# A hybrid decoder step on one core: row loads asked for one tile at a time, a new order of sums and scales at the end, value products in alternating column halves

## The chip, the cores and the metric

The kernel runs on one core of a Trainium2 chip (trn2). The metric is the device time of one execution in microseconds; lower is better. Three runs of the kernel before took 809.4, 810.62 and 812.31 us, so the median is 810.62 us.

## The reference

One step of a one-layer hybrid decoder, in float32, for a prompt of 512 tokens and 8 sample sequences of 8 tokens (576 tokens of width 1024 in all). All weights are shared by both groups. Cut to what matters here:

```
def layer(x):                                     # x: (576, 1024)
    P = [x_prev ; x] @ W_in                       # one projection for both head groups
    att = attention(q, k, v)                      # 8 query heads, 2 kv heads of 64, window 128;
                                                  # a sample sees 128 cached keys and its own 8
    rw  = rwkv7(...)                              # 8 heads of 64, delta-rule matrix state
    x1  = layer_norm(ALPHA * x + [att ; rw] @ W_o)
    probs = softmax(x1 @ W_router)                # 16 experts in 4 groups
    best group, then the best 2 experts in it     # gates: their probs, normalised
    h   = silu(x1 @ W_gate[e]) * (x1 @ W_up[e])   # per chosen expert, width 512
    y   = sum over the 2 experts of gate * (h @ W_down[e])
    return layer_norm(ALPHA * x1 + y)
```

The sample group's attention output is, for each of the 8 sequences and each kv head, probabilities times 128 cached value rows plus probabilities times the new value rows.

## The kernel before, in words

The five engines run written-out programs that meet at semaphores. SyncE (SP) issues most loads and stores, ScalarE (ACT) some stores, GpSimd (POOL) the indirect transfers (gathers and scatters of rows by index). Every engine takes its own program strictly in the order in which it is written, so whatever stands behind a wait waits too.

**Attention.** The projection runs over 20 column tiles (`project`, lines 752 to 768). Between tiles TensorE does a step of attention: `scores`, `p_turn` (transposes of the probabilities) and `pv` (lines 843 to 859), the value products. Steps 0 to 7 are the prompt's, step 8 is the samples'. `pv(8)` comes right after the last column tile: for each of 2 kv heads (the output's partitions 0 to 63 or 64 to 127, that is the left or right half of the array's columns) and each of 8 sequences one product with 128 cached rows (L856) and one with the 64 new rows (L857), both of 32 columns, accumulated in PSUM bank 5. A float32 product leaves two records in the trace. Behind them stand `head_sum(6)` (L870, L872), whose sum VectorE inverts (L1825), and the first transposes of the rwkv part (L921).

**Experts.** Tokens are sorted into 12 blocks of 128 slots (`NBLK` is 12); a block's lanes of 32 rows belong to one, two or three parts of experts (`LANES`). For block b TensorE runs gate and up products (`into_ff`, L1303), transposes of the hidden rows (`turn_h`, L1312) and the down product (`down`, L1326). ScalarE takes silu, half the copies and the store of a block's result (`y_copy`, lines 1655 to 1663), VectorE the product with up and the other half of the copies (`h_mul`, L2228; `y_copy`, L2234). Each of gate, up and down has three places in SBUF for weights; the weights of expert x go to place x % 3 when the expert three before has been used for the last time. SP's loop over b (lines 559 to 573) issues them: `load_mix(x)` gate and up, `load_down(x)` down. So the final but one down weights (x = 14) are issued at b = 9 and the last (x = 15) at b = 10.

**The end.** While block 10 and block 11 still run, the tokens' final rows are built from the blocks' results. Results of blocks 0 to 8 are stored to `expert_rows`, those of 9 to 11 to `late_rows`. There are seven row tiles: five of tokens in order (0 to 4, the last of 64 rows), `MID` (5) of 128 rows that need late results, and `TOP` (6) with the rows of block 11, which takes its results straight from PSUM.
- SP loads the token rows into `XB[0..4]` (L564) and the two norm rows, gain and bias, spread over 128 partitions (L566), into places that the last uses of gate weights set free, so behind a wait for the gate product of block 10.
- POOL gathers each token's two expert results into `YA[i]`, `YB[i]` (`gather_early`, L651), behind waits for gate and up of block 10 and for the stores of blocks 0 to 8; tiles 3 and 4 wait for the gathers of tiles 0 and 1. Then the rows of `MID`, and, when block 10's result is stored, three gathers from `late_rows` (`YO` for `TOP`, and `MID`'s two).
- VectorE: `sum_rows(i)` adds gated results to the rows (L2238, L2239). ScalarE: `spread(i)` takes mean and variance (L1612 to L1615). VectorE: `scale_rows(i)` normalises (L2278 to L2280), and SP stores tiles 0 to 4 (`store_rows`, L578). For `TOP`: `top_base` (L2299), then `top_rows` (L2307 to L2310, L2251 to L2254), whose statistics VectorE takes itself. POOL scatters `TOP` and `MID` into the output when all row stores have landed (L690).

The order of VectorE's program at the end is written out by hand (lines 2326 to 2343), and so is ScalarE's (lines 1672 to 1689):

```
# VectorE before
h_mul(10); xg_copy(11); y_copy(9); sum_rows(0); sum_rows(1); scale_rows(0); sum_rows(2); y_copy(10)
scale_rows(1); sum_rows(3); h_mul(11); sum_rows(4); scale_rows(2..4); top_base(); sum_rows(MID)
top_rows(); scale_rows(MID)
# ScalarE before
silu(10); xg_copy(11); h_copy(10); y_copy(9); spread(0); silu(11); spread(1); y_copy(10)
spread(2); spread(3); h_copy(11); spread(4); spread(MID); root("ln2", TOP); last copy and store
```

TensorE's order at the end: gate 11, down 10, up 11, `turn_h(11)`, down 11.

Of the kernel before, what the change touches and what calls it, by code (L numbers as in the profile page):

```python
# [15 lines left out]
P = 128  # L16
# [3 lines left out]
NS = 64  # L20
NB = 8
# [124 lines left out]
def hymba_step(nc, i_, o_):  # L146

    with ExitStack() as ctx:
# [164 lines left out]
        def trows(i):  # L313
            return P if i < 4 else NS
# [93 lines left out]
        def par_rows(p):  # L408
            return slice(64 * p, 64 * p + 64)
# [30 lines left out]
        def _(sp):  # L440
# [118 lines left out]
            for b in range(NBLK - 1):  # L559
                if b == NBLK - 2:  # L560
                    sp.wait_ge(sem("gate_ps"), b + 1)
                    for i in range(5):
                        r = trows(i)
                        sp.dma_start(XB[i][0:r], x1d[i * P:i * P + r, :]).then_inc(sem("ld_rows2"), 16)  # L564
                    for r_ in range(2):
                        sp.dma_start(ln2[r_], i_[("ln2_g", "ln2_b")[r_]][0:1, :].to_broadcast([P, D])) \  # L566
                          .then_inc(sem("ld_norm"), 16)
                for x in range(PLACES, E):
                    if LAST[x - PLACES] == b:
                        load_mix(x)  # L570
                for x in range(PLACES, E):
                    if LAST[x - PLACES] == b - 1:
                        load_down(x)
# [37 lines left out]
        def _(pool):  # L611
# [61 lines left out]
            pool.wait_ge(sem("up_ps"), NBLK - 1)  # L673
            pool.wait_ge(sem("y_st0"), 16 * ((LATE + 1) // 2))
            pool.wait_ge(sem("y_st1"), 16 * (LATE // 2))
            for i in range(5):
                gather_early(i)
# [16 lines left out]
            pool.wait_ge(sem("y_done"), 6)  # L694
            scatter(TOP, top_i)
            pool.wait_ge(sem("y_done"), 7)
            scatter(MID, list_i[:, 0:1])
# [37 lines left out]
        def _(pe):  # L735
# [107 lines left out]
            def pv(n):  # L843
                pe.wait_ge(sem("pt_act"), n + 1)
                pe.wait_ge(sem("pt_dve"), n + 1)
                if n < 8:
                    for kb in range(2):
                        for kv in range(2):
                            ins = mm(ps[par_rows(kv), 5, 0:256], Vt[:, n // 2 + kb, par_rows(kv)],
                                     PT[:, kb, kv * 256:kv * 256 + 256], start=kb == 0, stop=kb == 1)  # L850
                else:
                    for kv in range(2):
                        r = slice(kv * 64, kv * 64 + 64)
                        for b in range(NB):
                            c = (kv * 2 + b // 4) * P + 32 * (b % 4)
                            mm(ps[r, 5, b * 32:b * 32 + 32], vc[:, b, r], PT[:, 0, c:c + 32], start=True, stop=False)  # L856
                            ins = mm(ps[r, 5, b * 32:b * 32 + 32], Vs[0:NS, r], PT[0:NS, 1, c:c + 32],  # L857
                                     start=False, stop=True)
                ins.then_inc(sem("pv_ps"), 1)
# [524 lines left out]
        def _(act):  # L1384
# [288 lines left out]
            xg_copy(NBLK - 1)  # L1673
            h_copy(NBLK - 2)
            y_copy(NBLK - 3)
            spread(0)
            silu(NBLK - 1)
            spread(1)
            y_copy(NBLK - 2)
            spread(2)  # L1680
            spread(3)
            h_copy(NBLK - 1)
            spread(4)
# [32 lines left out]
        def _(dve):  # L1716
# [539 lines left out]
            def sum_rows(i):  # L2256
                if i < 5:
                    r = trows(i)
                    if i == 0:
                        dve.wait_ge(sem("ld_rows2"), 96)  # L2260
# [67 lines left out]
            y_copy(NBLK - 3)  # L2328
            sum_rows(0)
            sum_rows(1)  # L2330
            scale_rows(0)
            sum_rows(2)
            y_copy(NBLK - 2)
            scale_rows(1)
            sum_rows(3)
            h_mul(NBLK - 1)
            sum_rows(4)
            for i in range(2, 5):
                scale_rows(i)
            top_base()  # L2340
            sum_rows(MID)
            top_rows()
            scale_rows(MID)
# [61 lines left out]
```

## Time and profile before

| | us |
|---|---|
| median of 3 runs (lowest, highest) | 810.62 (809.4, 812.31) |
| the profiled execution | 810.16 |
| its span, first to last instruction | 808.2 |
| TensorE busy | 733.1 (91%) |
| VectorE busy | 348.3 (43%) |
| ScalarE busy | 187.9 (23%) |
| GpSimd busy | 65.5 (8%) |

In the chain that ended last TensorE has 77% of the span, VectorE 13%, transfers 3%, waiting for nothing that is shown 3%, ScalarE 3%, GpSimd 1%. The mean granted TensorE clock is 0.959 of full speed. The transfers moved 164.37 MB in all.

All times are microseconds from the first instruction of the span, so the execution's own time is 1.96 us longer than the span. A matmul's busy time is modelled and neighbours overlap, so the pitch from one start to the next says more than the length of one. Where an instruction waited, the profile names in brackets how long its engine sat idle and what ended it. Two records per float32 product are usual.

### The profile page before, as it was taken

The numbers are of one execution on the slowest core, as the hardware profiler recorded it, in microseconds if no ns is written. First come the engines' busy times: TensorE is split into PE (matmuls) and PEld (weight loads), VectorE is DVE, ScalarE is ACT, GpSimd is POOL, SyncE is SP. The second block draws the span as 40 slices with busy tenths as digits, with TensorE's granted clock in tenths as the row PEclk, the third lists the DMA queues.
The fourth block names the chain that finished last, engine by engine and source line by source line (L and its number), as shares of the span: only waits on it lengthen the run. The fifth ranks groups of instructions, "written<-read, shape, count | busy, mean of one in ns | idle before, by whom it ended". The sixth has DMA issues, their size and how long they took to land.

```text
span 808.2 us, 14866 instructions
## 1 busy us (share of the span) xinstructions
PE 733.1 (91%) x6452; PEld 435.3 (54%) x6452; DVE 348.3 (43%) x677; ACT 187.9 (23%) x418; POOL 65.5 (8%) x76
## 2 busy tenths in 40 slices
PE   6999999999998989887899994899999999999971
PEld 5767676777776777665544554344343333433330
DVE  2000159898756756447674357610111110110296
ACT  2222134335123333350310110101110110111362
POOL 0040000000000000005050000110000000000421
PEclk9999999999979999999999995899999999999986
DMA  5994120100080000000059900999999999999973
GB/s 185 306 341 166 51 78 26 53 1 2 1 249 16 4 3 4 4 3 1 3 135 393 394 32 14 310 406 403 429 422 405 431 426 425 419 430 413 383 249 119
DMA packets 35736, 164.37 MB, mean 203 GB/s; under 512 B 13509, under 2 KB 16069, under 8 KB 29269
## 3 DMA queue, kind: packets, MB, share of 16 engines
q1 hardware_dynamic: 27088, 132.68, 42.7%
q0 software_dynamic: 6192, 22.03, 7.4%
q10 hardware_dynamic: 2388, 8.68, 2.7%
q8 instruction: 52, 0.85, 0.4%
q14 instruction: 16, 0.12, 0.0%
HBM read 142.07 MB, written 21.35 MB: 202 GB/s over the span
## 4 chain that ended last, share of the span: by engine, by line
PE 77%; DVE 13%; DMA 3%; issue 3%; ACT 3%; POOL 1%; POOLq 0%; ACTq 0%; DVEq 0%
PE ps L1303 19%; PE ps L766 19%; PE ps L1174 8%; PE ps L1326 8%; DMA arena<-expert_rows,smalli 2%; PE ps L971 2%; PE ps L1289 1%; PE ps L785 1%; PE ps L956 1%; DVE arena L1907 1%; PE ps L840 1%; PE ps L999 1%; PE ps L991 1%; PE ps L1229 1%; PE ps L870 1%
## 5 line engine op out<-in xcount | busy, mean ns | idle before, releaser
L1303 PE MATMUL ps<-arena 128*32 128x512 f32 (+2 forms) x896 | 169.3, 600 | 1.9 <-ACT arena L1639 1.9
L766 PE MATMUL ps<-arena 128*128 128x256 f32 (+1 forms) x640 | 163.9, 414 | 1.6 <-DVE arena L1725 1.6
L766 PEld LDWEIGHTS ps<-arena 128*128 128x128 f32 x640 | 121.1, 192 | 36.4 <-issue 1.9
L1303 PEld LDWEIGHTS ps<-arena 128*32 128x32 f32 (+2 forms) x896 | 59.5, 130 | 103.1 <-issue 100.8
L1326 PE MATMUL ps<-arena 128*32 128x512 f32 (+2 forms) x448 | 86.6, 598 | 1.8 <-ACT arena L1652 1.8
L2228 DVE TENSOR_TENSOR arena<-arena,ps 128x512 f32<-128x512 f32 x12 | 8.2, 686 | 145.4 <-PE ps L1303 145.4
L1174 PE MATMUL ps<-arena 128*128 128x512 f32 (+1 forms) x160 | 66.4, 618 | 0.0
L1326 PEld LDWEIGHTS ps<-arena 128*32 128x32 f32 (+2 forms) x448 | 29.1, 130 | 51.4 <-issue 49.2
L1174 PEld LDWEIGHTS ps<-arena 128*128 128x128 f32 (+1 forms) x160 | 27.4, 188 | 35.2 <-issue 34.5
L2234 DVE COPY arena<-ps 128x512 f32<-128x512 f32 x11 | 7.6, 691 | 61.8 <-PE ps L1326 61.8
L646 POOL DMA_INDIRECT arena<-x_rows,smalli x12 | 11.4, 948 | 265.9 <-PE ps L1289 183.4
L629 POOL TENSOR_TENSOR arena<-arena 128x512 f32<-128x512 f32 x4 | 4.8, 1194 | 320.1 <-ACT arena L1565 320.1
L1639 ACT ACTIVATE arena<-ps 128x512 f32<-128x512 f32 x12 | 7.2, 597 | 101.1 <-PE ps L1289 101.1
L1531 ACT ACTIVATE arena<-ps 128x256 f32<-128x256 f32 (+1 forms) x44 | 16.5, 375 | 45.1 <-PE ps L956 45.1
L1442 ACT ACTIVATE arena<-arena,att_st 128x256 f32<-128x256 f32 (+1 forms) x36 | 17.7, 493 | 33.6 <-DVE att_st L1782 33.6
L1747 DVE COPY arena<-ps 128x512 f32<-128x512 f32 x1 | 0.7, 693 | 57.2 <-PE ps L794 57.2
L1652 ACT ACTIVATE arena<-ps 128x512 f32<-128x512 f32 x12 | 7.1, 595 | 69.1 <-PE ps L1312 69.1
L971 PE MATMUL ps<-arena 64*64 64x64 f32 x672 | 20.3, 230 | 3.0 <-DVE arena L1930 3.0
L1646 ACT ACTIVATE arena<-ps 128x512 f32<-128x512 f32 x12 | 7.2, 597 | 68.2 <-PE ps L1303 68.2
L991 PE MATMUL ps<-arena 64*64 64x64 f32 x672 | 19.0, 228 | 3.4 <-ACT arena L1531 2.1
L2040 DVE SCALAR_TENSOR_TENSOR arena<-arena,ps 128x1024 f32<-128x1024 f32 x4 | 4.9, 1222 | 32.4 <-PE ps L1174 32.4
L971 PEld LDWEIGHTS ps<-arena 64*64 64x64 f32 x672 | 14.8, 133 | 7.3 <-DVE arena L1930 5.6
(381 smaller groups left out, 998.8 us busy)
## 6 DMA issues: line engine op xcount, KB each, us to landing
arena<-in_w_gate SPq DMA_DIRECT2D x16, 2048.0 KB, 14.1
arena<-in_w_up SPq DMA_DIRECT2D x16, 2048.0 KB, 15.1
arena<-in_w_down SPq DMA_DIRECT2D x16, 2048.0 KB, 15.6
arena<-in_win SPq DMA_DIRECT2D x20, 512.0 KB, 3.6
expert_rows<-arena POOLq DMA_DIRECT2D x15, 512.0 KB, 11.3
expert_rows<-arena ACTq DMA_DIRECT2D x9, 512.0 KB, 10.9
arena<-in_wo SPq DMA_DIRECT2D x1, 4096.0 KB
arena<-in_x_prompt ACTq DMA_DIRECT2D x4, 512.0 KB, 6.7
```

What stands on the lines that cost most here:

```text
L646: pool.indirect_dma_start(out=xg[0:CAP, e % 2, :], out_offset=None, in_=x1d[:, :], in_offset=bass.IndirectOffsetOnAxis(ap=idx_i[0:CAP, e:e ...
L766: ins = mm(ps[:, bank_of[part, ct], 0:n], ring[:, ct % RING, k, :], xT[:, k, lo:lo + n], start=k == 0, stop=k == KT - 1)
L785: ins = mm(ps[:, 3 + 2 * (m % 2) + c, 0:hi - lo], w, src, start=True, stop=True)
L840: ins = pe.transpose(ps[0:kw, 5 + kb, g * P:(g + 1) * P], Sn[:, g, kb * P:kb * P + kw], ident)
L971: ins = mm(ps[par_rows(s % 2), 4 + 2 * g + h, (s // 2) * 64:(s // 2) * 64 + 64], BG[g][par_rows(h), s * P + 64:(s + 1) * P], X[g][par_rows ...
L991: ins = mm(ps[par_rows(h), 4 + 2 * g + s % 2, (s // 2) * 64:(s // 2) * 64 + 64], *((xt, w1) if l < L else (w1, xt)), start=True, stop=True)
L1174: ins = mm(half, m, wo[:, k, h * 512:(h + 1) * 512], start=k == 0, stop=k == KT - 1)
L1303: ins = mm(ps[lo:hi, bank, :], xgT[b % 2][:, k, lo:hi], W[x % PLACES][:, k, :], start=k == 0, stop=k == KT - 1)
L1326: ins = mm(ps[lo:hi, 5 + h, :], hT[b % 2][:, k, lo:hi], WD[x % 3][:, k, h * 512:(h + 1) * 512], start=k == 0, stop=k == FT - 1)
L1442: A(Sn[:, g, :], Sn[:, g, :], ACT.Exp, bias=st[:, 1, g:g + 1], accum_out=st[:, 3, g:g + 1])
L1531: T.up(A(XT[g][:, 0:W], ps[:, bank, 0:W], ACT.Copy), "xt2_ev")
L2228: T.up(TT(hh[0:R_, b % 2, :], sg[0:R_, b % 2, :], ps[0:R_, 3, :], ALU.mult), "h_ready")
```

## The change

Five edits, all of them in the order of things; no arithmetic is added or removed. SP: at b = 10 the row tile 0 is loaded first (with a semaphore of its own), then the down weights of expert 14, the norm rows, the row tiles 1 to 4, and after a wait for the gate product of block 11 the down weights of expert 15. POOL: tile 0's two gathers go ahead of the wait for the up product of block 10, and of the two scatters `MID` goes first. VectorE and ScalarE: a new order of sums, statistics, scales and copies, and `MID` is scaled before `top_rows`. VectorE's first sum waits for tile 0's rows, its second for the tiles 1 to 4. TensorE: the sample's value products run over sequences first, then over the two operands, and over the two kv heads innermost.

```diff
--- before.py
+++ after.py
@@ -559,16 +559,20 @@
             for b in range(NBLK - 1):
                 if b == NBLK - 2:
                     sp.wait_ge(sem("gate_ps"), b + 1)
-                    for i in range(5):
-                        r = trows(i)
-                        sp.dma_start(XB[i][0:r], x1d[i * P:i * P + r, :]).then_inc(sem("ld_rows2"), 16)
+                    sp.dma_start(XB[0], x1d[0:P, :]).then_inc(sem("ld_rows1"), 16)
+                    load_down(E - 2)
                     for r_ in range(2):
                         sp.dma_start(ln2[r_], i_[("ln2_g", "ln2_b")[r_]][0:1, :].to_broadcast([P, D])) \
                           .then_inc(sem("ld_norm"), 16)
+                    for i in range(1, 5):
+                        r = trows(i)
+                        sp.dma_start(XB[i][0:r], x1d[i * P:i * P + r, :]).then_inc(sem("ld_rows2"), 16)
+                    sp.wait_ge(sem("gate_ps"), b + 2)
+                    load_down(E - 1)
                 for x in range(PLACES, E):
                     if LAST[x - PLACES] == b:
                         load_mix(x)
-                for x in range(PLACES, E):
+                for x in range(PLACES, E - 2):
                     if LAST[x - PLACES] == b - 1:
                         load_down(x)
 
@@ -670,10 +674,11 @@
                     by_rows(dst[i][0:r], ysd, early_i[0:r, n, i:i + 1], f"yab{i % 3}")
 
             pool.wait_ge(sem("gate_ps"), NBLK - 1)
-            pool.wait_ge(sem("up_ps"), NBLK - 1)
             pool.wait_ge(sem("y_st0"), 16 * ((LATE + 1) // 2))
             pool.wait_ge(sem("y_st1"), 16 * (LATE // 2))
-            for i in range(5):
+            gather_early(0)
+            pool.wait_ge(sem("up_ps"), NBLK - 1)
+            for i in range(1, 5):
                 gather_early(i)
             pool.wait_ge(sem("down_ps"), NBLK - 1)
             by_rows(XB[MID], x1d, list_i[:, 0:1], "late_in")
@@ -692,9 +697,9 @@
 
             pool.wait_ge(sem("out"), 16 * (2 + 5))
             pool.wait_ge(sem("y_done"), 6)
+            scatter(MID, list_i[:, 0:1])
+            pool.wait_ge(sem("y_done"), 7)
             scatter(TOP, top_i)
-            pool.wait_ge(sem("y_done"), 7)
-            scatter(MID, list_i[:, 0:1])
             more = pool.value_load(flag_i[0:1, :], min_val=0, max_val=OVER)
             with pool.If(more > 0):
 
@@ -849,13 +854,13 @@
                             ins = mm(ps[par_rows(kv), 5, 0:256], Vt[:, n // 2 + kb, par_rows(kv)],
                                      PT[:, kb, kv * 256:kv * 256 + 256], start=kb == 0, stop=kb == 1)
                 else:
-                    for kv in range(2):
-                        r = slice(kv * 64, kv * 64 + 64)
-                        for b in range(NB):
-                            c = (kv * 2 + b // 4) * P + 32 * (b % 4)
-                            mm(ps[r, 5, b * 32:b * 32 + 32], vc[:, b, r], PT[:, 0, c:c + 32], start=True, stop=False)
-                            ins = mm(ps[r, 5, b * 32:b * 32 + 32], Vs[0:NS, r], PT[0:NS, 1, c:c + 32],
-                                     start=False, stop=True)
+                    for b in range(NB):
+                        for V, kb, rows in ((vc[:, b, :], 0, P), (Vs, 1, NS)):
+                            for kv in range(2):
+                                r = par_rows(kv)
+                                c = (kv * 2 + b // 4) * P + 32 * (b % 4)
+                                ins = mm(ps[r, 5, b * 32:b * 32 + 32], V[0:rows, r], PT[0:rows, kb, c:c + 32],
+                                         start=kb == 0, stop=kb == 1)
                 ins.then_inc(sem("pv_ps"), 1)
 
             def head_sum(n):
@@ -1671,16 +1676,16 @@
                     y_copy(b - 1)
             silu(NBLK - 2)
             xg_copy(NBLK - 1)
+            spread(0)
             h_copy(NBLK - 2)
             y_copy(NBLK - 3)
-            spread(0)
+            spread(1)
             silu(NBLK - 1)
-            spread(1)
-            y_copy(NBLK - 2)
             spread(2)
             spread(3)
+            y_copy(NBLK - 2)
+            spread(4)
             h_copy(NBLK - 1)
-            spread(4)
             spread(MID)
             root("ln2", TOP)
             act.wait_ge(sem("y_dve"), NBLK + 1)
@@ -2257,7 +2262,9 @@
                 if i < 5:
                     r = trows(i)
                     if i == 0:
-                        dve.wait_ge(sem("ld_rows2"), 96)
+                        dve.wait_ge(sem("ld_rows1"), 64)
+                    if i == 1:
+                        dve.wait_ge(sem("ld_rows2"), 80)
                     dve.wait_ge(sem(f"yab{i % 3}"), 32 * (i // 3 + 1))
                     ga, gb = S5[0:r, 9, i:i + 1], S5[0:r, 10, i:i + 1]
                 else:
@@ -2325,22 +2332,23 @@
                     y_copy(b - 1)
             h_mul(NBLK - 2)
             xg_copy(NBLK - 1)
-            y_copy(NBLK - 3)
             sum_rows(0)
             sum_rows(1)
+            y_copy(NBLK - 3)
             scale_rows(0)
             sum_rows(2)
-            y_copy(NBLK - 2)
             scale_rows(1)
             sum_rows(3)
+            scale_rows(2)
+            y_copy(NBLK - 2)
+            sum_rows(4)
+            scale_rows(3)
             h_mul(NBLK - 1)
-            sum_rows(4)
-            for i in range(2, 5):
-                scale_rows(i)
+            scale_rows(4)
             top_base()
             sum_rows(MID)
+            scale_rows(MID)
             top_rows()
-            scale_rows(MID)
             more = dve.value_load(flag_i[0:1, :], min_val=0, max_val=OVER)
             with dve.If(more > 0):
                 with dve.Fori(0, OVER) as it:
```

## Rows read from the trace of the kernel before

**Rows 1.** Timeline of TensorE, 204 to 232 us: start, us, engine, line, operation.

```profile
204.62 5.87 PE L766 MATMUL ps<-arena 128*128 128x256 f32 x22
210.42 1.08 PE L849 MATMUL ps<-arena 128*64 128x256 f32 x8
...
222.03 0.30 PE L856 MATMUL ps<-arena 128*64 128x32 f32 x2
222.26 0.30 PE L857 MATMUL ps<-arena 64*64 64x32 f32 x2
...
231.12 2.07 PE L870 MATMUL ps<-arena 128*128 128x512 f32 x2
```

**Rows 2.** Windows, 226 to 227 us: busy by engine, granted clock, DMA share, GB/s.

```profile
226.00:227.00 1.00, 1.00 (x8) 0.81 (x8) 0.00 (x0) 0.00 (x0) 0.00 (x0) 0.53 1.22 524
```

**Rows 3.** Timeline of VectorE at 233 us.

```profile
233.56 3.36 DVE L1825 RECIPROCAL arena<-ps 128x512 f32<-128x512 f32 x1 [8.99 <-PE ps L872]
```

**Rows 4.** Timeline of VectorE from 765 us.

```profile
765.43 1.29 DVE L2238 SCALAR_TENSOR_TENSOR arena<-arena 128x1024 f32<-128x1024 f32 x1 [5.71 <-DMA arena<-expert_rows,smalli]
...
770.53 1.28 DVE L2238 SCALAR_TENSOR_TENSOR arena<-arena 128x1024 f32<-128x1024 f32 x1
...
773.05 0.69 DVE L2234 COPY arena<-ps 128x512 f32<-128x512 f32 x1
...
776.23 1.28 DVE L2238 SCALAR_TENSOR_TENSOR arena<-arena 128x1024 f32<-128x1024 f32 x1
...
789.57 1.27 DVE L2299 SCALAR_TENSOR_TENSOR arena<-arena 128x1024 f32<-128x1024 f32 x1
...
793.40 0.75 DVE L2307 SCALAR_TENSOR_TENSOR arena<-ps,arena 128x512 f32<-128x512 f32 x1
...
800.63 1.29 DVE L2280 SCALAR_TENSOR_TENSOR arena<-arena,lnst 128x1024 f32<-128x1024 f32 x1
```

**Rows 5.** Timeline of SP's issues from 731 us.

```profile
731.86 0.33 SPq L517 DMA_DIRECT2D arena<-in_w_down  x1
739.34 2.42 SPq L564 DMA_DIRECT2D arena<-x_rows  x5
...
754.27 0.34 SPq L517 DMA_DIRECT2D arena<-in_w_down  x1
```

**Rows 6.** Timeline of TensorE at 761 us.

```profile
761.61 7.09 PE L1326 MATMUL ps<-arena 128*64 128x512 f32 x32
```

**Rows 7.** DMA queues (packets, MB, share) in 744:746, 748:750 and, twice, 760:762.

```profile
q1 hardware_dynamic: 227, 0.82, 102.2%
...
q1 hardware_dynamic: 139, 0.50, 103.8%
...
q1 hardware_dynamic: 33, 0.54, 63.1%
...
q0 software_dynamic: 41, 0.16, 19.0%
```

**Rows 8.** Timeline of POOL from 746 us.

```profile
746.98 0.94 POOL L651 DMA_INDIRECT arena<-expert_rows,smalli  x1 [43.34 <-PE ps L1303]
...
778.89 0.94 POOL L651 DMA_INDIRECT arena<-late_rows,smalli  x1 [8.78 <-DMA late_rows<-arena]
...
781.73 1.08 POOL L651 DMA_INDIRECT arena<-late_rows,smalli  x1 [0.30 <-issue]
```

**Rows 9.** DMA issues at 733, 773 and 782 us: KB each, us to landing.

```profile
expert_rows<-arena ACTq DMA_DIRECT2D x1, 512.0 KB, 10.4
...
late_rows<-arena ACTq DMA_DIRECT2D x1, 512.0 KB, 4.2
...
arena<-late_rows,smalli POOLq DMA_INDIRECT x1, 6.2
```

**Rows 10.** Timeline of ScalarE at 793 us.

```profile
793.52 1.06 ACT L1612 ACTIVATE arena<-arena 128x1024 f32<-128x1024 f32 x1 [8.32 <-DVE arena L2239]
...
796.21 0.29 ACT L1615 ACTIVATE lnst<-lnst,ln_eps 128x1 f32<-128x1 f32 x1
```

## The prediction, made before the change was built

> **What bounds the kernel now.** I read the chain of waits first (its shares stand in the table above): TensorE carries most of the span, but the last 43 us hang on VectorE and transfers. So there are two places to read, the sample group's value products near 222 us and the tail after 739 us; everything between is a chain that an earlier start carries along whole.
>
> At 222 us TensorE runs 32 small products one after another. The reader sees a pitch of 0.23 us per product (two records each), and 9.09 us from the first to the next line's product at 231.12 [rows 1]; 32 at 0.23 would be 7.4 us, the rest is the granted clock, which fell to its lower level (1.2 GHz) about 4 us into them [rows 2]. VectorE's reciprocal waited 8.99 us for the products' successor [rows 3], so TensorE is on the path here.
>
> In the tail VectorE is the bound from 765.43 us, when it starts the sum of token tile 1 after waiting for gathered rows, until its last write at 801.92 us; the span ends 6.3 us later [rows 4]. I call that start t1; from it to the end are 42.8 us.
>
> **Value products.** Removed: nothing; moved: 32 products, so that neighbours write different column halves. The prompt's value products are ordered so already: eight records of 256 columns take 1.08 us, 0.135 each, while full-width records of as many columns have a pitch of 0.26 [rows 1], so two halves overlap and a record costs half. Upper end of the gain: 32 x 0.115 = 3.7 us instead of 9.09, so 5.4 us (1.0 more if the clock stays up and the 2.07 us of L870 behind them halve). Lower end: no gain, or nothing lost, as the same products run. I take 5.4, the row of the same tile form being nearest. VectorE's reciprocal then starts 5.4 us sooner and nothing else is late next: its own inputs were ready 8.99 us before [rows 3].
>
> One thing differs from the prompt's products: operands of 128 and of 64 rows alternate after each pair. In the old order they alternated after each product, at 0.23 us with records that end at 0.30 [rows 1], so no product waited for the one before to end. The Trainium skill, TensorEngine Tiling (Array Packing), Tiling Modes, says that changing the tiling mode (not just the tile) drains TensorE; by that rule this gain would mostly go and the sum be about 5 us higher. No run here shows halves overlapping across such a change, and this is rival B.
>
> **What the SP queue carries.** Before, the final but one down weights (2.1 MB) were asked for at 731.86, the five row tiles from 739.34 (2.36 MB) and two norm rows (1.05 MB), the last down weights at 754.27 [rows 5]. Now, from 739.34: tile 0's rows (0.52 MB), those down weights, the norm rows, tiles 1 to 4 (1.83 MB); the last down weights follow once the last gate product ends, at 761.6, when TensorE takes up the down product [rows 6]. Rates when the SP queue has the engines: row tiles 0.82 MB in 2 us, so 0.41 MB/us; where the norm rows pass, 0.50 MB in 2 us, so 0.25 [rows 7]. Work: 0.52/0.41 + 2.1/0.41 + 1.05/0.25 + 1.83/0.41 = 1.3 + 5.1 + 4.2 + 4.5 = 15.1 us, from about 740.5 (an estimate, 1.2 us after the issue). Alone it would end at 755.6: the early bound.
>
> It is not alone. Tile 0's gathers no longer wait for the up product (the first was asked for at 746.98 [rows 8]); they wait for the store of block 8, which took 10.4 us to land, to about 743.8 [rows 9], behind the very down weights that are now out of its way, so about 740. A gather asked for at 746.98 had moved nothing by 750: the SP queue had the whole [rows 7, 8]; so first bytes near 743.5. From then the engines are shared. In 760 to 762 the weights had 33 packets and the gathers 41: packet for packet, 0.54 MB against 0.16, as a weight packet is four times as large [rows 7]. Row tiles have packets of the gathers' size (0.82 MB in 227), so there I take halves. By 743.5 the SP queue has had 3.0 of its 15.1 us; the rest of the weights, 3.4 us at 0.77 of the time, ends at 747.9 (wanted at 761.6, so hidden by 13 us); then 8.7 us of norm rows and tiles 1 to 4 at a half, 17.4 us, end at 765.3. The gathers of tiles 0 to 3 (4.2 MB, 10 us) last that long. This is the late bound. If block 8's store lands late after all, the gathers start later and the SP queue gets more of them done first: nearly the same end. I take **t1 = 764**, near the late bound because the rows show queues served in turn. Tile 0's sum itself may start some 6 us sooner; that buys nothing, since tile 1's sum now waits for all of tiles 1 to 4, last in the queue.
>
> The copy of block 9 is now queued behind tile 1's sum on VectorE, and the down product waits for it: it starts at 764 + 2.5 + 0.7 = 767.2 instead of 761.6 [rows 6]. That delays TensorE by 5.6 us but not the end: its last down product is still done some 8 us before VectorE comes to use it.
>
> **VectorE from t1.** A sum is 2.52 us, the copy and a scale 3.18, sum and scale 5.10, so a scale 2.58 and a copy 0.60 [rows 4]. New order: sum 1, copy 9, scale 0, sum 2, scale 1, sum 3, scale 2: t1 + 15.9, and only then the copy of block 10, which stood right behind sum 2 before. ScalarE's half of that copy follows its statistics of tile 3 (3.0 us [rows 10], after t1 + 13.3), so the store goes at t1 + 17.0; it was at t1 + 8.3. It lands in 4.2 [rows 9], GpSimd asks for the three mixed gathers 0.9 later and the third 2.84 after the first [rows 8], landing in 6.2 [rows 9]: t1 + 31.1. VectorE has finished scale 4 by t1 + 25, so some 6 us of idle time come in, where before it came to the same place only at t1 + 24.1 and did not wait [rows 4].
>
> Then base and sum of the mixed rows 3.83 [rows 4]; statistics on ScalarE 3.1 [rows 10], in which VectorE now idles, because the scaling stands ahead of the top rows that used to fill this gap; that scale and the top rows, 8.52 together as before; 6.3 to the end [rows 4]. Sum: t1 + 52.8, against 42.8. The tail has become 10 us longer behind t1.
>
> The order of the two scatters costs nothing: the one asked for first is covered by the top rows' 5.9 us (8.52 less a scale); without that cover it is an asking of GpSimd's, 0.94 [rows 8]. The last down weights arrive by about 770 and are wanted after 785; SP's stores of rows stand behind their wait, but the first of them is due at t1 + 6 only.
>
> **Sum.** Tail: 764 - 765.43 + 10.0 = +8.6; products -5.4; together +3.2 us on the profiled execution's 810.16 us (span 808.2): 813.4. That execution lies 0.46 under the median of the runs, well inside their spread. About 0.3% (2.4 us) is what a measurement can tell from no change.
>
> **Rivals.** A, the transfers end early. For: stragglers apart, the row tiles moved at 0.41 alone [rows 7], and the gathers may come too late to matter. If they get one packet in four, 8.7/0.77 = 11.3 us: t1 = 759.2, tail +3.8, total -1.6, 808.6, no change. If the SP queue is all but alone, t1 = 756.5, tail +1.1, total -4.3, 805.9: faster, the other side. It decides below t1 = 758.4, where 10.0 us of new waits are outrun. Against: equal packets in 760 to 762. B, the halves do not overlap across the change of operand rows: no gain, 818.8. For: no such pair in this trace. Against: the old order did not wait either. C, the change doesn't do what it says for the mixed rows: the gathers land sooner than t1 + 31 in an emptier machine, by up to 2.5 us, 810.9. D, slower still: all gathers of tiles 0 to 3 pass before the last row tile, 743.5 + 12.1 + 10.2 = 765.8, tail +10.4, total +5.0: 815.2.
>
> **Chances.** The forecast 0.40 (mostly slower, at its edge no change); A with a quarter 0.18 (no change); A alone 0.13 (faster); B 0.12, D 0.07 (slower); C 0.10 (no change). Of the forecast's 0.40 I put 0.06 into no change and of A's quarter 0.05 into faster. Faster 0.18, same 0.29, slower 0.53. Range: from A (805.9, half of it left out) to B (818.8, cut by little): 806.5 to 818.5.
>
> **What the profile after would show.** Right: L856's products done within some 4 us; the sum of tile 0 well ahead of tile 1's; VectorE's wait for row tiles before the sum of tile 1 to about 764; a gap of some 6 us before L2299 with the late gathers as releaser and one of 3 us before the scale of the mixed rows, released by ScalarE. Wrong: the pitch of L856 and L857 unchanged; tile 1's sum before 758; no gap before L2299.

## The result, and the profile after

The changed kernel takes 815.85 us in the median of 6 runs (814.93 to 817.86), the kernel before 810.56 beside it (809.4 to 812.31): ratio 1.0063, with a 95% interval from 1.0045 to 1.0081. It is 5.3 us slower, where 2.8 more than before's 810.62 had been forecast. The profiled execution took 816.3 us with a span of 814.5, so 6.3 us more than the span before. TensorE is busy for 728.7 us (89%), VectorE for 348.0 (43%); in the chain that ended last TensorE has 74% of the span (77% before), VectorE 12% (13%) and transfers 6% (3%): a part of what the end hangs on has moved from TensorE to transfers.

To place the 6.3 us I cut both spans at one instruction, VectorE's product with up of block 10, which TensorE releases and nothing of the tail touches. I call it the anchor, and the span behind it the tail. Before, the anchor is

```profile
746.29 0.69 DVE L2228 TENSOR_TENSOR arena<-arena,ps 128x512 f32<-128x512 f32 x1 [13.73 <-PE ps L1303]
```

and the tail was 61.9 us; after, the anchor stands at 741.65 and the tail is 72.85. So in this pair of profiles the anchor came 4.6 us sooner, and the tail lost 10.9.

The products first. TensorE's timeline after (start, length, engine, line, operation):

```profile
221.41 4.05 PE L862 MATMUL ps<-arena 128*64 128x32 f32 x64
225.39 2.07 PE L875 MATMUL ps<-arena 128*128 128x512 f32 x2
...
232.88 1.60 PE L950 MATMUL ps<-arena 64*64 64x128 f32 x32
```

and before, at the same rwkv product:

```profile
238.75 0.44 PE L945 MATMUL ps<-arena 64*64 64x128 f32 x4
```

From the first product to the line behind them it is 3.98 us, where it was 9.09 [rows 1]; to the 64x128 products 11.47 us, where it was 16.72 (238.75 less 222.03): 5.2 us gained. The clock still fell at their end, to 0.50, the lower of its two levels (1.2 GHz), as it had fallen among them before [rows 2]; the windows' columns are busy time by engine, granted clock, DMA share, GB/s:

```profile
226.00:228.00 2.00, 2.00 (x6) 1.08 (x5) 0.18 (x1) 1.90 (x4) 0.00 (x0) 0.50 0.68 295
```

The tail on VectorE, after. In brackets stands how long the engine was idle and what ended it:

```profile
741.65 0.69 DVE L2233 TENSOR_TENSOR arena<-arena,ps 128x512 f32<-128x512 f32 x1 [13.73 <-PE ps L1308]
...
748.26 1.29 DVE L2243 SCALAR_TENSOR_TENSOR arena<-arena 128x1024 f32<-128x1024 f32 x1 [4.96 <-DMA arena<-expert_rows,smalli]
...
761.32 1.29 DVE L2243 SCALAR_TENSOR_TENSOR arena<-arena 128x1024 f32<-128x1024 f32 x1 [10.45 <-DMA arena<-x_rows]
...
763.85 0.68 DVE L2239 COPY arena<-ps 128x512 f32<-128x512 f32 x1
...
777.22 0.68 DVE L2239 COPY arena<-ps 128x512 f32<-128x512 f32 x1
...
793.17 1.28 DVE L2306 SCALAR_TENSOR_TENSOR arena<-arena 128x1024 f32<-128x1024 f32 x1 [7.03 <-DMA arena<-late_rows,smalli]
...
800.15 0.16 DVE L2285 RECIPROCAL lnst<-lnst 128x1 f32<-128x1 f32 x1 [3.05 <-ACT lnst L1620]
...
807.38 1.28 DVE L2259 SCALAR_TENSOR_TENSOR arena<-arena,lnst 128x1024 f32<-128x1024 f32 x1
```

Three waits are to be seen. The sum of tile 1 (761.32, the prediction's t1) waits 10.45 us for row tiles, where it waited 5.71 for gathers [rows 4]. This longer wait costs little: from the anchor to t1 it is 19.7 us, where it was 19.1, since VectorE had been idle for most of that stretch before, too. Two waits are new: 7.03 us for the late gathers ahead of the top base, and 3.05 us for ScalarE's statistics of the mixed rows. From t1 to the end of the span it is 53.2 us, where it was 42.8: the two new waits are 10.08 of the 10.4 us more.

Where the row tiles were meanwhile is told by SP's issues and by the queues (packets, MB, share of the 16 engines) in 752 to 754 and 758 to 760; q1 is SP's, q0 the gathers':

```profile
735.13 0.38 SPq L517 DMA_DIRECT2D arena<-in_w_down  x1
...
736.50 2.03 SPq L569 DMA_DIRECT2D arena<-x_rows  x4
757.08 0.36 SPq L517 DMA_DIRECT2D arena<-in_w_down  x1
```

```profile
q0 software_dynamic: 114, 0.41, 50.7%
q1 hardware_dynamic: 110, 0.40, 49.4%
...
q0 software_dynamic: 158, 0.56, 93.5%
q1 hardware_dynamic: 22, 0.04, 8.1%
```

In the first window row tiles and gathers share the engines packet for packet. In the second nearly all rows are there, and a few last packets (0.04 MB) hold the sum for 3 us more; the last four, of 4 KB each, start one by one at 759.0, 759.4, 759.8 and 760.1. The row tiles had been asked for from 739.34 before, ahead of the norm rows [rows 5]. The same wait in the chain that ended last, and further down the late gathers:

```profile
738.00 23.30 DMA arena<-x_rows
...
785.94 7.21 DMA arena<-late_rows,smalli
```

The late gathers' own history on GpSimd: the first could be asked for when block 10's store, issued by ScalarE at 778.26 behind the copy at 777.22, had landed (the anchor plus 40.4 us; before, 778.89, the anchor plus 32.6 [rows 8]):

```profile
735.76 0.93 POOL L655 DMA_INDIRECT arena<-expert_rows,smalli  x1 [36.76 <-DMA expert_rows<-arena]
...
782.09 1.70 POOL L655 DMA_INDIRECT arena<-late_rows,smalli  x1 [7.70 <-DMA late_rows<-arena]
```

### The profile page after: what moved, and what is told of

Same layout as the page of the kernel before. It is cut to its first block, busy times and chain, and to the rows that moved or that the text cites. A ratio compares the mean times of both kernels' runs of the same rounds, so it can differ in the third digit from the quotient of the medians.

```text
span 814.5 us, 14867 instructions
## 1 busy us (share of the span) xinstructions
PE 728.7 (89%) x6452; PEld 431.3 (53%) x6452; DVE 348.0 (43%) x677; ACT 188.3 (23%) x418; POOL 64.2 (8%) x76
## 4 chain that ended last, share of the span: by engine, by line
PE 74%; DVE 12%; DMA 6%; ACT 4%; issue 3%; POOL 1%; SPq 0%; POOLq 0%; ACTq 0%; DVEq 0%
PE ps L771 19%; PE ps L1308 18%; PE ps L1179 8%; PE ps L1331 8%; DMA arena<-x_rows 3%; PE ps L976 2%; PE ps L1294 1%; PE ps L790 1%; DVE arena L1912 1%; PE ps L961 1%; PE ps L845 1%; PE ps L1004 1%; PE ps L996 1%; PE ps L1234 1%; DMA arena<-late_rows,smalli 1%
## 5 line engine op out<-in xcount | busy, mean ns | idle before, releaser
L1179 PE MATMUL ps<-arena 128*128 128x512 f32 (+1 forms) x160 | 64.6, 606 | 0.0
L1536 ACT ACTIVATE arena<-ps 128x256 f32<-128x256 f32 (+1 forms) x44 | 16.5, 375 | 45.4 <-PE ps L961 45.4
```

The lines of the kernel that those rows point to most:

```text
L1179: ins = mm(half, m, wo[:, k, h * 512:(h + 1) * 512], start=k == 0, stop=k == KT - 1)
L1536: T.up(A(XT[g][:, 0:W], ps[:, bank, 0:W], ACT.Copy), "xt2_ev")
```

## The experiments

Theory: the products gain about 5 us, and the tail loses 10, by copies that stand too late (block 10's store, so the late gathers), by the wait for statistics and by row tiles behind weights. Rivals: the products gain nothing lasting; TensorE, held by the late copy of block 9, sets the end; the rows' place in the queue is the whole of it. Upstream of the anchor, the anchors of profiled executions with the same products lie up to 2.6 us from their mean (740.3 us over the first eight with the new products), so in single profiles I compare tails, and in times the ratios to the kernel before. Tails scatter too: the four profiles with the tail of the kernel before have 61.9, 62.3, 62.7 and 64.0 us, so a difference of 2 us between two tails shows nothing by itself.

**The products alone** (kernel before plus the products' new order).

```diff
-for kv in range(2):
-    for b in range(NB):
...
+for b in range(NB):
+    for V, kb, rows in ((vc[:, b, :], 0, P), (Vs, 1, NS)):
+        for kv in range(2):
```

> The kernel before with the new order of the sample's value products alone. Theory: the products end 5.1 us sooner (3.98 instead of 9.09 us, as in the profile after) and all that follows is carried along, so 810.6 - 4.7 = 805.9 us, between 805.0 and 806.7. Rival (the gain is swallowed on the way, since VectorE or the transfers set the end anyway): 810.6, no change, and a longer wait elsewhere before the experts begin.

Measured: 803.62 us, ratio 0.9936 (0.9909 to 0.9964), 1.4 us below the range expected. The profile's tail is 63.96 us, within 2.1 of before's 61.9. VectorE's waits are the old ones:

```profile
757.84 1.29 DVE L2238 SCALAR_TENSOR_TENSOR arena<-arena 128x1024 f32<-128x1024 f32 x1 [5.96 <-DMA arena<-expert_rows,smalli]
...
783.00 1.28 DVE L2299 SCALAR_TENSOR_TENSOR arena<-arena 128x1024 f32<-128x1024 f32 x1 [0.93 <-DMA arena<-late_rows,smalli]
```

So the gain upstream is carried to the end, as far as the intervals tell, and this part of the change alone beats both kernels.

**The rest alone** (the changed kernel with the old products).

```diff
-for b in range(NB):
-    for V, kb, rows in ((vc[:, b, :], 0, P), (Vs, 1, NS)):
-        for kv in range(2):
...
+for kv in range(2):
+    for b in range(NB):
...
```

> The changed kernel with the old order of the value products. Theory: the other four edits cost 10 us together, so 815.9 + 4.7 = 820.6 us; the tail from the end of the gate product of block 10 is as long as in the changed kernel. Rival (the changed tail is slow only because it begins at another moment against the transfers): the tail differs by over 2 us and the time lies under 818.5.

Measured: 821.71 us, ratio 1.0147 (1.0116 to 1.0178); tail 72.34, as in the changed kernel. The tail's edits cost 1.5% by themselves, and the two parts add: 0.9936 times 1.0147 is 1.0082, at the upper end of the interval of the whole (1.0081).

**Top rows ahead of the mixed rows' scaling again**, with the old order of scatters:

```diff
             sum_rows(MID)
-            scale_rows(MID)
             top_rows()
+            scale_rows(MID)
```

> The changed kernel with the top rows ahead of the scaling of the mixed rows again, and the scatters in their old order. Theory: the wait of 3.05 us for ScalarE's statistics is filled with the top rows' work, so 815.9 - 3.0 = 812.9 us. Rival (the last scatter was worth the edit, or TensorE's last product is late for the top rows): less than 1.5 us is won, over 814.4, with a new wait of VectorE ahead of the top rows.

Measured: 811.89 us, ratio 1.0023 (1.0007 to 1.0039); tail 69.52, so 3.3 us shorter. No wait stands behind the mixed sum any more, and the last one in VectorE's timeline is

```profile
792.98 1.28 DVE L2306 SCALAR_TENSOR_TENSOR arena<-arena 128x1024 f32<-128x1024 f32 x1 [6.75 <-DMA arena<-late_rows,smalli]
```

The 3.05 us are the price of that one place in the order; the interval lies wholly below the changed kernel's (1.0045 to 1.0081).

**Copy of block 9 between the sums of tiles 0 and 1:**

```diff
             sum_rows(0)
-            sum_rows(1)
             y_copy(NBLK - 3)
+            sum_rows(1)
```

> The changed kernel with VectorE's copy of block 9 between the sums of tiles 0 and 1, so that TensorE's down product of block 10 does not wait for tile 1's rows. Theory: TensorE starts that product 7.6 us sooner and the end moves by the copy's 0.6 us alone, 815.3 us. Rival (TensorE's idle time of 7.6 us and the clock it loses are what costs): 4 to 7 us are won, 809 to 812.

Measured: 814.18 us, ratio 1.007 (1.0047 to 1.0093); tail 72.31. TensorE's down product of block 10 had waited in the changed kernel:

```profile
764.68 8.49 PE L1331 MATMUL ps<-arena 128*64 128x512 f32 x32 [7.63 <-DVE arena L2239]
```

and TensorE's timeline here is:

```profile
754.71 7.09 PE L1331 MATMUL ps<-arena 128*64 128x512 f32 x32
...
780.56 1.12 PE L1317 MATMUL ps<-arena 128*128 128x128 f32 x4 [11.69 <-DVE arena L2233]
```

The down product starts without its wait of 7.6 us, and TensorE idles 11.69 us later instead, until VectorE gets to the product with up of block 11. The tail is 0.5 us shorter, which is within its scatter, and the time is the changed kernel's: that TensorE sets the end is out.

**Both copies early** (the same, block 10's copy behind the sum of tile 2 on VectorE, and ahead of the statistics of tile 2 on ScalarE):

```diff
             sum_rows(2)
+            y_copy(NBLK - 2)
             scale_rows(1)
...
             scale_rows(2)
-            y_copy(NBLK - 2)
```

> The changed kernel with VectorE's copy of block 9 behind the sum of tile 0 and both engines' copies of block 10 where they stood before: behind the sum of tile 2 on VectorE and ahead of the statistics of tile 2 on ScalarE. Theory: the store of block 10 leaves some 8 us sooner, the mixed gathers land before VectorE comes to them, the wait of 7.0 us before L2306 goes, and with the copy's 0.6 us the time is 815.9 - 7.6 = 808.3 us; the start of tile 1's sum and the wait of 3.05 us for the mixed rows' statistics stay. Rival (the gathers land late because of the traffic of the row stores, not because they are asked for late): under 3 us are won, over 813.

Measured: 809.13 us, ratio 0.9984 (0.9958 to 1.001); tail 67.85, so 5.0 us shorter. The late gathers are waited for 2.41 us instead of 7.03:

```profile
788.87 1.28 DVE L2306 SCALAR_TENSOR_TENSOR arena<-arena 128x1024 f32<-128x1024 f32 x1 [2.41 <-DMA arena<-late_rows,smalli]
```

The wait shrank, where it was expected to go, because the store landed late: it left at 770.64, 28.3 us behind the anchor and no longer 36.6, but took 7.0 us to land instead of 3.0, with row stores and gathers on the engines (1.04 and 0.77 MB in 770 to 778). So the late gathers could be asked for only 4.3 us sooner. Together with the top rows' place (3.3), these places in the orders account for 8.3 of the tail's 10.9 us.

**Row tiles 1 to 4 ahead of the weights and norm rows:**

```diff
                     sp.dma_start(XB[0], ...)
+                    for i in range(1, 5):
+                        ...
                     load_down(E - 2)
                     for r_ in range(2):
                         ...
-                    for i in range(1, 5):
-                        ...
```

> The changed kernel with the rows of tiles 1 to 4 ahead of the down weights and the norm rows in SP's queue. Theory: tile 1's sum waits for the last row tile because that stands behind 3.7 MB and shares the engines with the gathers packet for packet; now the rows land early and the sum waits for its second gather, about 5 us sooner (19.7 us after VectorE's last product with up before became 14.5), so 815.9 - 5.3 = 810.6 us, between 809 and 812.5. Rival (the engines are full and only their total counts): the gathers come later by as much, tile 1's sum starts within 2 us of where it did, and the time is over 813.5.

Measured: 814.74 us, ratio 1.0046 (1.002 to 1.0073), tail 71.7: no clear change, and the rival's time. Its reason was not quite right: the sum of tile 1 does start 3.8 us sooner after the anchor, and is now released by gathers, but at tile 3 a new wait takes most of it back:

```profile
757.36 1.29 DVE L2243 SCALAR_TENSOR_TENSOR arena<-arena 128x1024 f32<-128x1024 f32 x1 [4.49 <-DMA arena<-expert_rows,smalli]
...
770.92 1.29 DVE L2243 SCALAR_TENSOR_TENSOR arena<-arena 128x1024 f32<-128x1024 f32 x1 [2.69 <-DMA arena<-expert_rows,smalli]
```

I take it that the bytes ahead of that sum are the same, whatever their order; no run tests this by itself. In 762 to 764 the last down weights move 0.74 MB and the gathers 0.11:

```profile
q1 hardware_dynamic: 45, 0.74, 100.5%
q0 software_dynamic: 37, 0.11, 15.3%
```

**The last down weights later** (products alone, plus one wait on SP, which asks for them when gate of block 11 is done; by the row above, they starve the gathers):

```diff
+                if b == NBLK - 2:
+                    sp.wait_ge(sem("gate_ps"), b + 2)
                 for x in range(PLACES, E):
                     if LAST[x - PLACES] == b - 1:
                         load_down(x)
```

> The kernel before with the new order of the value products and one thing more: the last down weights wait for the gate product of block 11 (they were asked for 7.4 us ahead of it). Theory: next to the gathers the weights have four times their bytes per packet, and held the second gather of tile 1 up by 6 us; without them VectorE goes from the sum of tile 0 straight to that of tile 1, and the end comes 4.5 us sooner than with the products alone (803.6), 799.1 us, between 798 and 801. The weights land before TensorE's last product wants them. Rival (the gathers are held up by the rows and norm rows, or TensorE then waits for the weights): 803 or more.

Measured: 806.37 us, ratio 0.9949 (0.9928 to 0.997), a miss by 7 us. The wait of 5.96 us at tile 1 is gone, its sum starts right behind tile 0's; but the end hangs on the late gathers:

```profile
753.81 1.28 DVE L2240 SCALAR_TENSOR_TENSOR arena<-arena 128x1024 f32<-128x1024 f32 x1
...
785.31 1.28 DVE L2301 SCALAR_TENSOR_TENSOR arena<-arena 128x1024 f32<-128x1024 f32 x1 [4.96 <-DMA arena<-late_rows,smalli]
```

The top base starts 45.4 us behind the anchor (739.86 here), where it was 45.3 with the products alone: what VectorE gained at tile 1 became wait. The weights now run beside the last early gathers (0.52 MB to 0.09 in 762 to 764), and block 10's store behind them takes 7.8 us to land.

**All mends of the changed kernel together** (rows ahead, both copies early, the product with up of block 11 sooner, top rows first, old scatters); on VectorE:

```diff
             sum_rows(0)
-            sum_rows(1)
             y_copy(NBLK - 3)
+            sum_rows(1)
             scale_rows(0)
             sum_rows(2)
+            y_copy(NBLK - 2)
             scale_rows(1)
             sum_rows(3)
             scale_rows(2)
-            y_copy(NBLK - 2)
+            h_mul(NBLK - 1)
...
```

> The changed kernel with its rows ahead of the weights, the copies of blocks 9 and 10 as early as in the run before last, VectorE's product with up of block 11 behind the scale of tile 2, the top rows ahead of the scale of the mixed rows, and the scatters in their old order. Theory: the three waits are separate and their prices add up, 5.3 + 7.6 + 3.0, so 815.9 - 15.9 = 800.0 us, up to 803 if TensorE's last product then ends after VectorE comes to it. Rival (the gains overlap, one wait taking the place of another): over 805.

Measured: 805.35 us, ratio 0.9956 (0.9927 to 0.9985), tail 64.9. The rival was right, the savings overlap: VectorE's waits are now 6.68 us for gathers at tile 1 and 3.50 at tile 3, 0.26 for the late ones. So the order of the tail, mended, is no better than the old one with the new products.

**Row stores held until the late gathers are there** (the kernel with the later weights, plus one wait on SP; in 772 to 786 stores had moved 1.33 MB beside the gathers' 1.57):

```diff
+            sp.wait_ge(sem("yab2"), 80)
             for i in range(5):
                 store_rows(i)
```

> The kernel before with the new products and the last down weights behind the last gate product, and all five row stores held until the late gathers have landed. Theory (late gathers set the end there, delayed by the row stores that they share the engines with): the third late gather lands about 6 us after its asking instead of 8, VectorE's wait of 4.96 us before the top base shrinks to 2 to 3, time 803.5 to 805. The stores, 2.4 MB at 0.41 MB a us, are over by 789, before the first scatter is asked for at about 794. Rival (the stores take nothing, the late gathers are slow by themselves, or the stores then hold the scatters): the wait stays above 4, time 806 or more.

Measured: 802.86 us, ratio 0.9901 (0.987 to 0.9931), tail 59.9, and the wait is down to 0.77 us:

```profile
782.43 1.28 DVE L2302 SCALAR_TENSOR_TENSOR arena<-arena 128x1024 f32<-128x1024 f32 x1 [0.77 <-DMA arena<-late_rows,smalli]
```

The third late gather is there 6.0 us after its asking (776.39), where it took 9.0 with the later weights alone, and the row stores move nothing in between. So stores that nobody waits for had delayed gathers that set the end, by more than I expected. Holding the stores with the weights at their old place was not tried.

**Operands in turned order** (products alone; every second sequence takes the 64-row operand first, so the operand rows change 8 times and not 15):

```diff
-for V, kb, rows in ((vc[:, b, :], 0, P), (Vs, 1, NS)):
+both = ((vc[:, b, :], 0, P), (Vs, 1, NS))
+for at, (V, kb, rows) in enumerate(both if b % 2 == 0 else both[::-1]):
     for kv in range(2):
         ...
-                 start=kb == 0, stop=kb == 1)
+                 start=at == 0, stop=at == 1)
```

> The kernel before with the new products, every second sequence taking its two operands in the turned order, so that the products change between 128 and 64 operand rows 8 times and no longer 15 times. Theory (a change costs nothing beside the halves' overlap): the 64 records take 3.8 to 4.1 us again, as 3.86 and 3.98 before, and the time is that of the kernel before with the new products alone, 802 to 806. Rival (each change drains the array): seven drains fewer; if a drain is worth even one record at its pitch in one half, 0.115 us, the records take 0.8 us less, about 3.1.

Measured: 800.70 us, ratio 0.9881 (0.9842 to 0.992). My theory missed and the rival was right, nearly to the figure. TensorE's timeline with the products alone, then here, then a window behind the products here:

```profile
222.53 3.86 PE L857 MATMUL ps<-arena 128*64 128x32 f32 x64
226.32 1.47 PE L870 MATMUL ps<-arena 128*128 128x512 f32 x2
```

```profile
222.14 3.02 PE L858 MATMUL ps<-arena 128*64 128x32 f32 x64
225.09 1.13 PE L871 MATMUL ps<-arena 128*128 128x512 f32 x2
```

```profile
226.00:228.00 2.00, 2.00 (x19) 1.84 (x17) 1.58 (x1) 1.97 (x4) 0.00 (x0) 1.00 1.18 508
```

2.95 us to the next line instead of 3.79 with the products alone (222.53 to 226.32 there, both at a granted clock of 1.00 until 226): 0.84 us for seven changes, 0.12 each. And here the clock stayed at 1.00 behind them. TensorE's next 128x512 product starts 8.1 us behind the first value product (at 230.25), where it was 9.4 (at 231.97): 1.3 us gained. The rest of the 2.9 us between the two medians is not placed.

**Turned operands without alternating halves** (the kernel before, the same turning inside its old loops, 16 changes for 31):

```diff
-mm(ps[r, 5, ...], vc[:, b, r], ..., start=True, stop=False)
-ins = mm(ps[r, 5, ...], Vs[0:NS, r], ..., start=False, stop=True)
+both = ((vc[:, b, r], 0, P), (Vs[0:NS, r], 1, NS))
+for at, (V, kb, rows) in enumerate(both if b % 2 == 0 else both[::-1]):
+    ins = mm(ps[r, 5, ...], V, ..., start=at == 0, stop=at == 1)
```

> The kernel before with its products still all of one half first, but every second sequence taking its two operands in the turned order: 16 changes between 128 and 64 operand rows and no longer 31, and no overlap of halves at all. Theory (each change costs about 0.12 us, as the run with turned operands showed: 0.96 us for some seven of them): the 64 records take 15 x 0.12 = 1.8 us less than 9.09, and more where the clock then stays up (at full clock, 0.21 us a product at 19 records in 2 us, less 0.06, times 32: 4.8 us): between 4.8 and 7.3. Rival (changes cost only between overlapping halves, the old order waits for nothing of the kind): 8.5 to 9.1 us.

Measured: 807.25 us, ratio 0.9964 (0.9942 to 0.9985). TensorE's timeline:

```profile
221.91 6.68 PE L858 MATMUL ps<-arena 128*64 128x32 f32 x64
228.52 2.08 PE L871 MATMUL ps<-arena 128*128 128x512 f32 x2
```

6.61 us instead of 9.09, with no overlap of halves in it. By the starts of single records in the trace, two products take 0.35 us at full clock where they took 0.46 [rows 1]: one change saved, 0.11 us. A record behind a change starts 0.15 us after the one ahead of it, one of the next product without a change 0.06 us. So the old order did pay for its changes.

**Turned operands, later weights and held stores together** (the kernel with held stores, plus the turning):

```diff
-for V, kb, rows in ((vc[:, b, :], 0, P), (Vs, 1, NS)):
+for at, (V, kb, rows) in enumerate(both if b % 2 == 0 else both[::-1]):
```

> The kernel before with the new products in turned operands, the last down weights behind the last gate product and the row stores held until the late gathers have landed. Theory: the gains add, as the products act before the experts and the two others in the tail. Turned operands took the ratio from 0.9936 to 0.9881, weights and stores from 0.9936 to 0.9901; together 0.985, 797 to 799. Rival (the late gathers, asked for at a time that the last down product sets, hold the end): what the products give is not lost in that case either, so the time lies between 799 and 801.

Measured: 801.84 us (797.42 to 804.96), ratio 0.9895 (0.9862 to 0.9929); span 798.7, tail 59.8. Theory and rival both expected less. It can't be told from turned operands alone (0.9881): the shorter tail is there in the profile as in the run before, but the anchor stood 2.8 us later than in the profile with turned operands, whose work up to there is the same. That the two gains add was not shown. Of the versions run, turned operands in the kernel before is the simplest of the fastest; the intervals of this one, of held stores and of the products alone overlap, so what is won beyond the products alone rests on the traces.

## Why the prediction was right, and where its reasons were not

The sum held: 815.85 against 813.4, slower as forecast, and the sign came about as said, 10 us of new waits in the tail against 5 us from the products. That t1 came within 2 us was in part luck: two errors in it nearly cancelled. By steps:

**Value products, -5.4.** Right in size: 5.1 us at the next line, 5.2 at the rwkv products, 5.9 between the times of the changed kernel with old and with new products. The reason given was only part of it. The prediction said that the old order "did not wait either" when operand rows alternate, since the next record started before the former ended. The turned runs show the contrary: a change costs 0.11 to 0.12 us, so the old order's 31 cost about 3.5 us of its 7.4 at full clock. The new order gained in three ways, by about 1.7 us each (an estimate from these pitches): by 16 changes less, by overlapping halves, and by ending about when the clock falls, which had cost the old order the rest of its 9.09. A modelled end of 0.30 us beside a pitch of 0.23 was no proof that nothing was waited for; a record of 32 columns at 0.115 us, beside 0.135 for one of 256 [rows 1], should have made me ask.

The Trainium skill, TensorEngine Tiling (Array Packing), Tiling Modes, says that changing the mode drains TensorE; the runs agree, with 0.11 to 0.12 us a change. Rival B drew the wrong conclusion from it: the rule charged the old order more than the new one (31 changes to 15), so it spoke for the change.

That the clock might stay up (1.0 more) was left out of the sum, rightly: the line behind took 2.07 us again. With turned operands and alternating halves it did stay up in both profiles, but it did so too in the profile with held stores, whose products are those of the change (granted 1.00 from 222 to 232, against 0.50 in 226 to 228 after). So what decides it at this place stays open.

**t1 = 764.** The mis-sized term. In before's clock the sum of tile 1 started at 766.0 (761.32 plus 4.64), 2.0 us later than taken and just beyond rival D's 765.8. Equal packets were right: 95 to 98, 117 to 111, 110 to 114 in windows from 744 to 754. Two terms were not. The norm rows had been put at 0.25 MB a us of the whole engines; beside the gathers they went as fast as row tiles (SP's queue moved 0.80 MB in 744 to 748, when its order puts the norm rows there, and 0.78 in 750 to 754), so they took about 5 us, where 8.4 had been worked out (4.2 at a half). So the queue's bulk ended at about 758, in before's clock 762.6, and not at the late bound of 765.3. But the last 0.04 MB took 3 us more, and a sum that waits for all of four tiles waits for the last packet. The prediction read rates "stragglers apart" and then left the stragglers out of t1. That the rows' place among the loads is not the lever is what the rows asked for ahead suggest: 3.8 us gained at tile 1, most of it lost at tile 3.

**From t1 to the end, +10.0.** Measured +10.4. The gap before the top base was put at 6 us and was 7.03, with the late gathers as its releaser; the wait for statistics was put at 3.1 and was 3.05. Undone one by one, they gave back 5.0 and 3.3 us. The store landed sooner than taken (3.0 us for 4.2) and the last gather later (7.2 for 6.2).

**No cost.** The copy of block 9 delayed TensorE, without cost that can be told: 0.5 us of the tail when undone. The order of the scatters was not tried by itself, but the profiles show that it gained a little: from VectorE's last write to the end of the span it is 5.8 to 5.9 us in all five profiles with the new order (808.66 to 814.5 in the changed kernel), and 6.3 to 6.4 in the others (805.34 to 811.7 with the top rows first).

**Rivals.** A (transfers end early) fell with t1 beyond its 758.4, B with products that took 3.98 us. C (late gathers sooner) fell with the gap of 7.03 us. D was nearest in time (815.2), since t1 came out as late as there, though by stragglers and not because all gathers passed first: the queues shared evenly until about 758.

## What to carry to other kernels

Count how often neighbouring small products change their operand rows, and order them so that two with the same rows meet: here a change cost as much as two records in one half or four in alternating halves, and a turned order with the same work took 0.84 us out of 3.79. In a tail that hangs on a chain of copy, store and gather, keep the copy that opens the chain ahead of everything that merely can run, and keep bulk transfers that nobody waits for out of the stretch in which the gathers run: queues share by packets, so weights, with the larger packets, took the larger part, and finished rows, with packets of the gathers' size, about half. Moving only one of them can move the wait: the later weights alone gained nothing until the stores were held too. Filling a gap matters as much as shortening work: scaling the mixed rows one place sooner moved it into a 3 us wait that the top rows had covered.

## What the runs showed of the hardware

- A change between products with 128 and with 64 operand rows cost 0.11 us (halves apart) to 0.12 us (halves alternating), while neighbouring records in alternating halves without a change are down to about 0.03 us: 2.95 us less 8 changes at 0.12, over 64 records.
- Packets, not bytes, are shared: 45 packets of weights moved 0.74 MB while 37 of gathers moved 0.11 (rows ahead, 762 to 764).
- Norm rows spread over 128 partitions moved 0.50 MB in 2 us with the engines to themselves [rows 7], and beside gathers 0.80 MB in 4 us on half of the engines, the pace of row tiles there.
- A gather asked for at 735.76 moved its first bytes only after 740, with the SP queue at 101 to 103% of the engines in between: 4 to 5 us, where the prediction took 3.5.
